# The GLU product of a hybrid layer turned and moved ahead of three filter taps, and one PSUM sum copied out between two roundings

## The chip, the cores and the metric

The kernel runs on the eight cores of one Trainium2 chip. Every core holds 64 of the 512 tokens, and the cores do not speak to each other, so each runs its own copy of one program. The metric is the device time of the slowest core in microseconds (us); less is better.

## What is computed

One layer of a diffusion backbone over 512 latent tokens and 256 context tokens, 1024 channels wide, in fp32. A single projection of the modulated, normalised tokens feeds three branches and their gates: latent attention, a bidirectional S5 state-space layer, and an order-2 Hyena long convolution by FFT. Each branch goes through a matrix to 1024 channels, the three are gated and summed, `w_out` follows, and then a SwiGLU block of 2816 hidden channels. The change touches the ends of two branches:

```python
def s5_glu(y, w_glu):
    y = jax.nn.gelu(y)
    return y * jax.nn.sigmoid(y @ w_glu.astype(jnp.float32))

    y = v
    for o, g in enumerate((g1, g2)):
        y = g * long_conv(y, filt[:, o, 0], filt[:, o, 1], bias[o])
```

In the first, `y` has 64 own tokens and 512 channels on each core and `w_glu` is 512 x 512. In the second, each core computes the long convolutions of all 512 tokens in two halves of 256 channels (the second order needs all of the first), and keeps only its own tokens at the end.

## The kernel before

The program is written by hand for each engine: a TensorE (PE) block, a ScalarE (ACT) block, a VectorE (DVE) block, a GpSimd (POOL) block and a SyncE (SP) block. The order within each block is the order of the text, and the engines meet at counting semaphores. `bank(b, n, o)` is n fp32 columns of PSUM bank b. `open_(b, name)` makes PE wait until bank b has been emptied, `close(ins, which, name)` lets others wait for the product, and `taken[name]` is the emptying of its bank. The last statement of three of the blocks before the stretch of the change is `phase_end(3)`, at which all engines wait for each other.

**The stretch behind phase 3** (PE lines 956 to 1003) has the end of the S5 branch in it and the filters of the first convolution. The filter taps come as four tiles, `taps(0, 0)` to `taps(0, 3)`: each is a few small matmuls into bank 5 (L977, L979, L980). DVE multiplies each by a window in `tap_tile(0, t)`, which writes `tw` and frees bank 5 for the next tile, and `tap_fold(0, k)` turns two tiles into sums and differences (`sd`, `tw`). ACT rounds the folded tiles to `y_hi` (L1156), POOL subtracts to get `y_lo` (L2143), and then PE takes the filter's spectra (`filter_spectrum`, L556 to L558). With four matmuls for each of four output tiles, `glu` (L961) computes the GLU's projection transposed, channels on partitions, from `ygT`, which ACT made by Gelu (L1446) from DVE's `yT`. ACT's sigmoid of it goes into `tmp[0]` (L1449), DVE multiplies it with `ygT` into `bT[1]`, and `branch(1, 4)` (L563) takes that through the branch's matrix into bank 4. `warm(f)` is a one-element activation that loads a function's table. `folded(b, n, x, w, first, last)` multiplies the same 64-column stationary tile with two moving tiles, one for each half of the partitions.

```python
def folded(b, n, x, w, first, last):
    for hf in range(2):
        ins = pe.matmul(PS[half(hf), 512 * b:512 * b + n], x, w[hf], start=first, stop=last)
    return ins
```

**The loop over four convolutions** (`it` 0 to 3; the first order of both halves of the channels, then the second order) follows. For each, PE takes the spectra of the signal (`signal_spectra`), DVE multiplies them with the filter's, ACT and POOL round the products to `y_hi` and `y_lo`. For `it` 0 and 1 an inverse transform follows into banks 6 and 7, which ACT copies to `parts` and which DVE turns into the signal of `it` 2 and 3 (`next_signal`; ACT rounds its two tiles into `u_hi`, DVE subtracts to get `u_lo`). For `it` 2 and 3 PE makes only the own tokens' sum in bank 6 (`("c", it)`, L1047), ACT copies it to `ysum`, PE folds it (L1055) into bank 7, and DVE multiplies it into `bT[0]`. Between them PE computes adaLN rows by `ada(v, 5)` (L563, four chunks of 1 MB of weights each), and DVE adds their bias in `ada_out`.

**Weights** come through SP (L2321) in 1 MB chunks, most into five slots `plain`, the late ones also into slots `late_plain` that become free in the loop; SP's order is worked out from the order in which PE uses and frees the slots. The GLU's weights are one such chunk, and its slot is the one into which the first adaLN chunk behind it goes.

Of the kernel before, what the change touches and what calls it, by code (L numbers as in the profile page):

```python
# [26 lines left out]
P = 128  # L27
# [62 lines left out]
def build(nc, a, out):  # L90
# [3 lines left out]
    with ctx:  # L94
# [21 lines left out]
        def bank(b, n=512, o=0):  # L116
            return PS[:, 512 * b + o:512 * b + o + n]
# [393 lines left out]
        def _(pe):  # L511
# [443 lines left out]
            def glu():  # L955
                c, w = plain_chunk()
                pe.wait_ge(s["ygT"], 1)
                open_(4, "glu")
                for n in range(4):
                    for k in range(4):  # L960
                        ins = pe.matmul(bank(4, TO, n * TO), w[:, k, n * P:(n + 1) * P], ygT[:, k, :],  # L961
                                        start=(k == 0), stop=(k == 3))
                close(ins, "glu", "glu")
                ends["plain", c] = ends["glu"]


            def taps(it, t):
# [25 lines left out]
                close(spectrum(filter_bank(it, j), f[0:2], f[2:4], j), "hy", ("G", it, j))  # L993

            taps(0, 0)
            taps(0, 1)
            glu()
            taps(0, 2)
            taps(0, 3)
            pe.wait_ge(s["s5o"], 1)  # L1000
# [119 lines left out]
        def _(act):  # L1120
# [30 lines left out]
            def phase_end(k):  # L1151
                act.drain().then_inc(s_phase, 1)  # L1152
                act.wait_ge(s_phase, 3 * k)
# [283 lines left out]
            act.wait_ge(s["psteps"], 1)  # L1437
            load_filter(1)
            act.wait_ge(s["ul0"], 2)
            phase_end(3)  # L1440


            load(own_raw[:, :, :, :], a["dft_own"].rearrange("(j p) x t -> p j x t", p=P), "own")
            warm(ACT.Gelu_apprx_tanh)
            act.wait_ge(s["yT"], 1)
            after().activation(ygT[:, :, :], yT[:, :, :], ACT.Gelu_apprx_tanh).then_inc(s["ygT"], 1)  # L1446
            warm(ACT.Sigmoid)
# [32 lines left out]
            for it, (half_, o) in enumerate(CONVS):  # L1480
# [9 lines left out]
                if it < 3:  # L1490
                    for j in range(3 if it == 0 else 0, 4):
                        filter_out(it + 1, j)
                if it in (1, 2):

                    for t in range(2):
                        act.wait_ge(s["ut"], 2 * (it - 1) + t + 1)
                        copy(u_hi[it - 1][:, t::2, :], tmp[t][:, :].rearrange("p (x c) -> p x c", x=2)).then_inc(s["uth"], 1)
                if o == 0:
                    for t in range(2):
                        wait(act, ends[("c", it, t)])  # L1500
                        if it:
                            act.wait_ge(s["ut"], t + 1)
                        copy(parts[t][:, :], bank(6 + t)).then_inc(bank_free[6 + t], 1)
                        wait(act, taken["c", it, t])
                        act.drain().then_inc(s["qs"], 1)
                else:
                    wait(act, ends["c", it])
                    copy(ysum[:, :], bank(6, HC)).then_inc(bank_free[6], 1)
                    wait(act, taken["c", it])
                    act.drain().then_inc(s["ys"], 1)  # L1510
                if it == 2:

                    for hf in range(2):
# [45 lines left out]
        def _(dve):  # L1559
# [440 lines left out]
            def filter_phase(it, j):  # L2000
# [12 lines left out]

            tap_tile(0, 0)
            tap_tile(0, 1)
            tap_fold(0, 0)

            dve.wait_ge(s["ygT"], 1)
            dve.wait_ge(s["sig"], 1)
            tt(bT[1][:, :, :].rearrange("p n t -> p (n t)"), ygT[:, :, :].rearrange("p n t -> p (n t)"), tmp[0][:, 0:HC],  # L2020
               ALU.mult).then_inc(s["s5o"], 1)
            tap_tile(0, 2)
            tap_tile(0, 3)
            tap_fold(0, 1)
# [31 lines left out]
            for it, (half_, o) in enumerate(CONVS):  # L2056
# [27 lines left out]
                if it < 3:  # L2084
                    for j in range(4):
                        filter_phase(it + 1, j)
                if it in (0, 2):
                    ada_out((0, 3)[it // 2], 5)
                if it in (1, 2):
                    dve.wait_ge(s["ytl"], 4 * (it + 1))  # L2090
                    next_signal(it - 1)
                dve.wait_ge(s["ytl"], 4 * (it + 1))
                if o:
                    wait(dve, ends["e", half_])
# [373 lines left out]
```

## Time and profile before

| | us |
|---|---|
| three runs | 648.87, 651.5, 652.53 |
| median | 651.5 |
| the profiled execution's own time | 649.97 |
| its span, slowest core (core 5) | 648.2 |
| spans of the eight cores | 641.1 to 648.2 |
| PE busy in it | 508.6 |
| DVE busy in it | 336.6 |
| ACT busy in it | 189.3 |
| POOL busy in it | 171.3 |

Times in the profile count from the first instruction of the core's span. A row of the timeline gives the start, the length, the engine, the line of the kernel, the operation, output and inputs, how often it occurs, and in brackets how long the engine had been idle before it and what ended the wait. fp32 matmuls show as two records each, so "x32" are 16 matmuls of the program; PEld is TensorE's loading of the stationary tile.

### The profile page before, as it was taken

What the parts mean: (1) busy time and instruction counts of PE and PEld (TensorE: products, weight loads), DVE (VectorE), ACT (ScalarE), POOL (GpSimd) and SP (SyncE); (2) the same over time, 40 slices, a digit from 0 to 9 for tenths busy, and PEclk for the clock granted to TensorE, in tenths of its full rate; (3) what the DMA queues carried; (4) which work ended last, traced back from release to release, by engine and by line L of the source; (5) the groups of instructions that cost most, each with busy time, mean ns of one, the idle gap of its engine ahead of it and who ended that gap; (6) DMA issues with size and microseconds to landing.
All of it is one profiled execution on the core that took longest, in us unless ns stands there. A gap on an engine that the chain in (4) does not pass through costs nothing.

```text
span 648.2 us, 7775 instructions; the slowest of 8 cores (641.1 to 648.2 us)
## 1 busy us (share of the span) xinstructions
PE 508.6 (78%) x2693; PEld 323.8 (50%) x2693; DVE 336.6 (52%) x616; ACT 189.3 (29%) x276; POOL 171.3 (26%) x244
## 2 busy tenths in 40 slices
PE   1763999787997947977889688789589596699894
PEld 1612877676565413476534374368575463233331
DVE  1689661545275344349899833884848762200101
ACT  3346223323352444255660021231131312100200
POOL 0019880000000880067685011231302320000000
PEclk9985999967999867979978757688669779788777
DMA  8999139201740410222888935090211999999992
GB/s 244 342 327 304 44 67 127 65 2 38 211 131 0 143 65 1 65 83 56 266 244 296 336 112 213 13 318 1 65 66 50 310 315 341 346 334 337 327 354 75
DMA packets 39298, 113.96 MB, mean 176 GB/s; under 512 B 2329, under 2 KB 13209, under 8 KB 35676
## 3 DMA queue, kind: packets, MB, share of 16 engines
q1 hardware_dynamic: 35168, 102.64, 49.1%
q10 hardware_dynamic: 4092, 10.83, 6.9%
q8 instruction: 21, 0.34, 0.2%
q14 instruction: 17, 0.14, 0.1%
HBM read 111.63 MB, written 0.26 MB: 173 GB/s over the span
## 4 chain that ended last, share of the span: by engine, by line
PE 48%; DVE 32%; DMA 6%; issue 5%; ACT 4%; SPq 2%; DVEq 1%; POOL 1%; ACTq 1%; POOLq 0%
PE PS L563 16%; DVE tmp L1579 6%; PE PS L556 6%; DMA first_plain<-in_ada_w 5%; PE PS L557 5%; PE PS L558 5%; DVE sz L1579 4%; DVE tw L1579 2%; PE PS L977 2%; PE PS L699 2%; DVE sw L1579 1%; DVE sw L1919 1%; PE PS L783 1%; PE PS L980 1%; DVE sd L1579 1%
## 5 line engine op out<-in xcount | busy, mean ns | idle before, releaser
L2143 POOL TENSOR_TENSOR y_lo<-tw,y_hi 128x1024 fp32r<-128x1024 f32 x8 | 19.3, 2414 | 104.7 <-ACT y_hi L1156 104.7
L563 PE MATMUL PS<-late_plain,mT 128*64 128x512 f32 (+1 forms) x184 | 44.5, 650 | 1.7 <-ACTq L1528 1.7
L563 PE MATMUL PS<-plain,silx 128*64 128x512 f32 x128 | 36.3, 729 | 3.7 <-DMA plain<-in_ada_w 2.7
L556 PE MATMUL PS<-h_hi,whi 128*128 128x512 f32 x80 | 33.2, 415 | 6.6 <-DVE wlo L1582 6.6
L1582 DVE TENSOR_TENSOR wlo<-raw,whi 128x1024 fp32r<-128x1024 f32 (+1 forms) x14 | 19.0, 1360 | 31.6 <-ACT whi L1149 30.7
L557 PE MATMUL PS<-h_lo,whi 128*128 128x512 f32 x80 | 32.2, 403 | 0.0
L558 PE MATMUL PS<-h_hi,wlo 128*128 128x512 f32 x80 | 32.1, 401 | 0.0
L2214 POOL MEMSET cbd<- 128x2048 f32 x1 | 1.8, 1804 | 113.0 <-ACTq L1152 113.0
L2143 POOL TENSOR_TENSOR y_lo<-tmp,y_hi 128x512 fp32r<-128x512 f32 x16 | 20.4, 1277 | 41.9 <-ACT y_hi L1156 41.9
L563 PEld LDWEIGHTS PS<-late_plain,mT 128*64 128x64 f32 x184 | 14.4, 155 | 30.6 <-issue 28.3
L1579 DVE TENSOR_TENSOR gF<-PS,gF 128x512 f32<-128x512 f32 (+1 forms) x3 | 1.9, 647 | 49.4 <-PE PS L563 48.9
L1579 DVE TENSOR_TENSOR tmp<-PS,Gs 128x512 f32<-128x512 f32 (+1 forms) x36 | 23.8, 660 | 6.7 <-PE PS L558 2.3
L556 PE MATMUL PS<-y_hi,fw_hi 128*128 128x256 f32 x64 | 20.8, 324 | 8.1 <-POOL y_lo L2143 8.1
L556 PE MATMUL PS<-whi,h_hi 128*128 128x512 f32 x32 | 13.9, 433 | 14.4 <-issue 13.0
L1149 ACT ACTIVATE whi<-raw 128x1024 fp32r<-128x1024 f32 (+1 forms) x14 | 14.2, 1015 | 34.6 <-DMA raw<-in_w_in 31.8
L1579 DVE TENSOR_TENSOR tw<-PS,plain 128x512 f32<-128x512 f32 x16 | 11.1, 692 | 25.0 <-PE PS L980 24.3
L563 PEld LDWEIGHTS PS<-plain,silx 128*64 128x64 f32 x128 | 10.6, 161 | 26.8 <-issue 21.3
L1156 ACT ACTIVATE y_hi<-tmp 128x512 fp32r<-128x512 f32 x16 | 10.1, 632 | 44.8 <-DVE tmp L1579 25.6
L599 PE MATMUL PS<-ones,sqc 128*128 128x1 f32 x56 | 12.3, 353 | 13.4 <-DVE sqc L1579 13.4
L1156 ACT ACTIVATE y_hi<-tw 128x1024 fp32r<-128x1024 f32 x8 | 8.5, 1059 | 46.3 <-DVEq L1997 46.2
L1579 DVE TENSOR_TENSOR tmp<-tmp 128x256 f32<-128x256 f32 (+1 forms) x38 | 20.1, 529 | 2.9
L563 PE MATMUL PS<-plain,ho 128*64 128x512 f32 x96 | 21.5, 600 | 0.0
(415 smaller groups left out, 1328.1 us busy)
## 6 DMA issues: line engine op xcount, KB each, us to landing
plain<-in_ada_w SPq DMA_DIRECT2D x21, 1024.0 KB, 11.1
plain<-in_w_in SPq DMA_DIRECT2D x15, 1024.0 KB, 16.8
late_plain<-in_ffn_w_gu SPq DMA_DIRECT2D x13, 1024.0 KB, 22.6
raw<-in_w_in SPq DMA_DIRECT2D x12, 512.0 KB, 6.2
late_plain<-in_ffn_w_down SPq DMA_DIRECT2D x6, 1024.0 KB, 23.8
plain<-in_ffn_w_down SPq DMA_DIRECT2D x5, 1024.0 KB, 23.2
late_plain<-in_ffn_w_gu SPq DMA_DIRECT2D x6, 768.0 KB, 25.1
plain<-in_window SPq DMA_DIRECT2D x4, 1024.0 KB, 10.5
```

Of the source, the lines that this page charges most:

```text
L556: pe.matmul(o, w[0], x[0], start=first, stop=False)
L557: pe.matmul(o, w[0], x[1], start=False, stop=False)
L558: return pe.matmul(o, w[1], x[0], start=False, stop=last)
L563: ins = pe.matmul(PS[half(hf), 512 * b:512 * b + n], x, w[hf], start=first, stop=last)
L599: ins = pe.matmul(bank(0, 1, (KT + 1) * i + t), sqc[i % 2][:, 0, t0:t0 + P], ones[:, 0:1], start=True, stop=True)
L699: ins = pe.matmul(bank(b, 2 * NCH, 2 * NCH * j), uch2[:, 2 * i + j].rearrange("c s m -> c (s m)"), const("ORDER", NCH), start=True, stop=True)
L977: pe.matmul(bank(5, HC), x[:, f0:f0 + P], w[0], start=True, stop=(t > 0))
L1149: after().activation(whi[i][:, 0:kt * n], raw[i][:, 0:kt * n], ACT.Copy).then_inc(s_hi, 1)
L1156: return after().activation(o, i, ACT.Copy)
L1579: return after().tensor_tensor(o, x, y, op)
L1582: return after().tensor_tensor(o, x, hi_.bitcast(F32), ALU.subtract)
L2143: return pool.tensor_tensor(o, x, y, op)
```

## The change

The GLU product now has the 64 tokens of `ygT` as its stationary tile and 256 columns of weights moving, for both halves of the channels: eight matmuls in place of sixteen. Its result has tokens on partitions, so behind the sigmoid two transposes turn it back into bank 1 (`glu_turned`), and DVE multiplies from there. On PE the product stands behind `taps(0, 0)`, the transposes behind `taps(0, 1)`. On DVE the multiplication stands ahead of `tap_fold(0, 0)`. ACT loads the Gelu table before the end of phase 3. In the loop, for `it` 2, ACT copies the own tokens' sum between the two roundings to `u_hi`, and DVE adds the adaLN bias behind `next_signal` instead of ahead of it.

```diff
@@ TensorE
                 open_(4, "glu")
-                for n in range(4):
-                    for k in range(4):
-                        ins = pe.matmul(bank(4, TO, n * TO), w[:, k, n * P:(n + 1) * P], ygT[:, k, :],
-                                        start=(k == 0), stop=(k == 3))
+                for k in range(4):
+                    ins = folded(4, HC, ygT[:, k, :], (w[:, k, 0:HC], w[:, k, HC:W5]), k == 0, k == 3)
                 close(ins, "glu", "glu")
                 ends["plain", c] = ends["glu"]
+
+            def glu_turned():
+                pe.wait_ge(s["sig"], 1)
+                open_(1, "sgT")
+                for i in range(2):
+                    ins = pe.transpose(bank(1, P, i * P), tmp[0][:, i * P:(i + 1) * P], ident)
+                close(ins, "glu", "sgT")
...
             taps(0, 0)
+            glu()
             taps(0, 1)
-            glu()
+            glu_turned()
             taps(0, 2)
@@ ScalarE
             act.wait_ge(s["ul0"], 2)
+            warm(ACT.Gelu_apprx_tanh)
             phase_end(3)
...
             load(own_raw[:, :, :, :], a["dft_own"].rearrange("(j p) x t -> p j x t", p=P), "own")
-            warm(ACT.Gelu_apprx_tanh)
             act.wait_ge(s["yT"], 1)
...
+                def sum_out():
+                    wait(act, ends["c", it])
+                    copy(ysum[:, :], bank(6, HC)).then_inc(bank_free[6], 1)
+                    wait(act, taken["c", it])
+                    act.drain().then_inc(s["ys"], 1)
+
                 if it in (1, 2):
                     for t in range(2):
                         act.wait_ge(s["ut"], 2 * (it - 1) + t + 1)
                         copy(u_hi[it - 1][:, t::2, :], tmp[t][:, :].rearrange("p (x c) -> p x c", x=2)).then_inc(s["uth"], 1)
+                        if (it, t) == (2, 0):
+                            sum_out()
...
-                else:
-                    wait(act, ends["c", it])
-                    copy(ysum[:, :], bank(6, HC)).then_inc(bank_free[6], 1)
-                    wait(act, taken["c", it])
-                    act.drain().then_inc(s["ys"], 1)
+                elif it == 3:
+                    sum_out()
@@ VectorE
             tap_tile(0, 1)
+
+            wait(dve, ends["sgT"])
+            o, x = (v[:, :, :].rearrange("p (h i) t -> p i h t", h=2) for v in (bT[1], ygT))
+            tt(o, x, bank(1, 2 * P).rearrange("p (i h t) -> p i h t", i=2, h=2), ALU.mult).then_inc(bank_free[1], 1)
+            wait(dve, taken["sgT"])
+            dve.drain().then_inc(s["s5o"], 1)
             tap_fold(0, 0)
-
-            dve.wait_ge(s["ygT"], 1)
-            dve.wait_ge(s["sig"], 1)
-            tt(bT[1][:, :, :].rearrange("p n t -> p (n t)"), ygT[:, :, :].rearrange("p n t -> p (n t)"), tmp[0][:, 0:HC],
-               ALU.mult).then_inc(s["s5o"], 1)
             tap_tile(0, 2)
...
-                if it in (0, 2):
-                    ada_out((0, 3)[it // 2], 5)
                 if it in (1, 2):
                     dve.wait_ge(s["ytl"], 4 * (it + 1))
                     next_signal(it - 1)
+                if it in (0, 2):
+                    ada_out((0, 3)[it // 2], 5)
```

TensorE behind the last product of the S5 layer, before (`w_0` are the filter's weights, `hidn` and `hidr` its hidden layer forward and turned, `plain` the weight slots):

```order
L977 MATMUL PS<-w_0_188,hidn 128x256 [waits bank_free5,in_w3_0,phase]
L979 MATMUL PS<-w_0_188,hid_61 128x256
L980 MATMUL PS<-w_0_188,hidn 128x256
L977 MATMUL PS<-w_0_188,hidr 128x256 [waits bank_free5]
L980 MATMUL PS<-w_0_188,hidr 128x256
L961 MATMUL PS<-ygT,plain_75 128x64 [waits bank_free4,s_ygT,plain_in2]
L961 MATMUL PS<-ygT,plain_75 128x64 x15
L977 MATMUL PS<-w_0_188,hidn 128x256 [waits bank_free5]
```

And with the change, at the same place:

```order
L982 MATMUL PS<-w_0_188,hidn 128x256 [waits bank_free5,in_w3_0,phase]
L984 MATMUL PS<-w_0_188,hid_61 128x256
L985 MATMUL PS<-w_0_188,hidn 128x256
L563 MATMUL PS<-plain_75,ygT 64x256 [waits bank_free4,s_ygT,plain_in2]
L563 MATMUL PS<-plain_75,ygT 64x256 x7
L982 MATMUL PS<-w_0_188,hidr 128x256 [waits bank_free5]
L985 MATMUL PS<-w_0_188,hidr 128x256
L968 MATMUL PS<-cst,tmp_56 128x128 [waits bank_free1,s_sig]
L968 MATMUL PS<-cst,tmp_56 128x128
L982 MATMUL PS<-w_0_188,hidn 128x256 [waits bank_free5]
```

The product has moved ahead of the second tile of taps and has half as many matmuls, four times as wide; the two transposes stand where it was.

VectorE between the second and the third tile of taps, before:

```order
L1579 TENSOR_TENSOR tw_194<-PS,plain_76 128x512 [waits pe_hy]
L1579 TENSOR_TENSOR sd<-tw_194 128x512 [waits bank_free5]
L1579 TENSOR_TENSOR sd<-tw_194 128x512
L1579 TENSOR_TENSOR tw_194<-sd 128x2x256 [waits dve_chain]
L1579 TENSOR_TENSOR tw_194<-sd 128x2x256
L1579 TENSOR_TENSOR bT_67<-ygT,tmp_56 128x256 [waits s_sig,s_ygT]
L1579 TENSOR_TENSOR tw_195<-PS,plain_76 128x512 [waits pe_hy]
```

And with the change:

```order
L1590 TENSOR_TENSOR tw_194<-PS,plain_76 128x512 [waits pe_hy]
L1590 TENSOR_TENSOR bT_67<-ygT,PS 128x2x2x64 [waits bank_free5,pe_glu]
L1590 TENSOR_TENSOR sd<-tw_194 128x512 [waits bank_free1]
L1590 TENSOR_TENSOR sd<-tw_194 128x512
L1590 TENSOR_TENSOR tw_194<-sd 128x2x256 [waits dve_chain]
L1590 TENSOR_TENSOR tw_194<-sd 128x2x256
L1590 TENSOR_TENSOR tw_195<-PS,plain_76 128x512 [waits pe_hy]
```

The four operations of the fold now stand between the GLU's multiplication and the third tile.

ScalarE in `it` 2 of the loop, before, from the first rounding to `u_hi`:

```order
L1156 ACTIVATE u_hi_192<-tmp_56 128x2x256 [waits s_ut]
L1156 ACTIVATE u_hi_192<-tmp_57 128x2x256 [waits s_ut]
L1156 ACTIVATE ysum<-PS 128x256 [waits pe_hy]
L1163 DMA xoF<-in_x_own 64x512 [waits bank_free6]
L1163 DMA nfF<-in_norm_ffn 64x512
```

And with the change:

```order
L1162 ACTIVATE u_hi_192<-tmp_56 128x2x256 [waits s_ut]
L1162 ACTIVATE ysum<-PS 128x256 [waits pe_hy]
L1162 ACTIVATE u_hi_192<-tmp_57 128x2x256 [waits bank_free6,s_ut]
L1169 DMA xoF<-in_x_own 64x512
L1169 DMA nfF<-in_norm_ffn 64x512
```

The copy of the sum now stands ahead of the second rounding.

## Rows read from the trace of the kernel before

**Rows 1.** Span and mean granted TensorE clock of core 3; DMA share by fortieths, page's core 5.
```profile
core 3: 648.0 us, clock 0.832
...
DMA  8999139201740410222888935090211999999992
```

**Rows 2.** Chain that ended last, core 5, behind phase 3: start, us, what.
```profile
378.33 7.01 PE PS L961 x32
...
388.20 1.22 PE PS L977 x2
389.42 0.87 PE PS L980 x2
...
390.31 0.70 DVE tw L1579
...
395.39 2.35 POOL y_lo L2143
```

**Rows 3.** Timeline of ACT and DVE, core 5, 374 to 387 us.
```profile
374.65 0.42 ACT L1446 ACTIVATE ygT<-yT 128x256 f32<-128x256 f32 x1
...
375.52 0.69 DVE L1579 TENSOR_TENSOR tw<-PS,plain 128x512 f32<-128x512 f32 x1 [3.18 <-PE PS L980]
...
379.16 1.46 DVE L1579 TENSOR_TENSOR sd<-tw 128x512 f32<-128x512 f32 x2
...
385.44 0.39 ACT L1449 ACTIVATE tmp<-PS 128x256 f32<-128x256 f32 x1 [8.81 <-PE PS L961]
...
385.97 0.42 DVE L1579 TENSOR_TENSOR bT<-ygT,tmp 128x256 f32<-128x256 f32 x1 [3.85 <-ACTq L1451]
```

**Rows 4.** Timeline of the weight loads, core 5: GLU, and one pair in `branch(1, 4)`.
```profile
378.26 6.90 PEld L961 LDWEIGHTS PS<-ygT,plain 128*128 128x128 f32 x32 [0.65 <-issue]
...
391.97 0.24 PEld L563 LDWEIGHTS PS<-plain,bT 128*64 128x64 f32 x2 [0.62 <-issue]
```

**Rows 5.** Timeline of PE, core 5: four transposes, and a 64-column product without halves.
```profile
45.61 1.12 PE L622 MATMUL PS<-cst,tmp 128*128 128x128 f32 x4 [0.81 <-ACTq L1198]
...
209.64 6.66 PE L749 MATMUL PS<-plain,ho 128*64 128x256 f32 x16 [0.78 <-ACTq L1152]
```

**Rows 6.** Chain, core 5, later tiles of taps.
```profile
399.67 0.74 PE PS L977 x2
...
400.94 0.53 PE PS L980 x2
```

**Rows 7.** Stretches of core 5, then of core 2: from:to, us, busy by engine, clock, DMA.
```profile
372.00:393.00 21.00, 18.71 (x58) 13.06 (x60) 8.50 (x14) 4.83 (x7) 2.34 (x1) 0.51 0.34 118
394.00:413.00 19.00, 13.48 (x71) 9.82 (x67) 9.60 (x17) 5.51 (x7) 5.03 (x2) 0.81 0.46 166
...
394.50:401.00 6.50, 6.50 (x21) 5.15 (x21) 2.07 (x4) 1.33 (x2) 0.00 (x0) 0.50 0.65 255
```

**Rows 8.** Timeline of PE: adaLN product of core 5; first spectrum and adaLN product, core 2.
```profile
415.57 1.98 PE L563 MATMUL PS<-plain,silx 128*64 128x512 f32 x4 [0.97 <-issue]
...
392.66 0.42 PE L556 MATMUL PS<-y_hi,fw_hi 128*128 128x256 f32 x1 [2.19 <-POOL y_lo L2143]
...
412.24 2.79 PE L563 MATMUL PS<-plain,silx 128*64 128x512 f32 x5 [0.96 <-issue]
```

**Rows 9.** Timeline of core 5 around the own tokens' sum of `it` 2.
```profile
518.72 0.63 ACT L1156 ACTIVATE u_hi<-tmp 128x512 fp32r<-128x512 f32 x1 [2.42 <-DVE tmp L1579]
519.43 0.39 ACT L1156 ACTIVATE ysum<-PS 128x256 f32<-128x256 f32 x1
...
519.91 1.11 PE L1055 MATMUL PS<-cst,ysum 128*128 128x64 f32 x4 [3.45 <-ACTq L1510]
...
518.72 1.48 DVE L1582 TENSOR_TENSOR u_lo<-tmp,u_hi 128x512 fp32r<-128x512 f32 x2
...
521.20 0.29 DVE L1579 TENSOR_TENSOR bT<-PS,g2c 128x128 f32<-128x128 f32 x1 [1.00 <-PE PS L1055]
```

**Rows 10.** Waits of core 3 from 540 us on: us in total, times, longest.
```profile
PE PS L563 <- DMA late_plain<-in_ffn_w_down: 1.4, 4, 0.7
```

## The prediction

> **What bounds the kernel now.** I read the spans of the cores first. Core 5 is the slowest with 648.2 us and core 3 stands beside it with 648.0 us [rows 1], so a gain counts only if both have it. Then the chain that ended last, from phase 3 on. It runs over TensorE and VectorE in turns: the second tile of taps, the GLU product with 7.01 us, the third tile, a VectorE multiplication that frees bank 5, the fourth tile (1.22 and 0.87 us), another multiplication at 390.31, a fold, a rounding, and POOL's subtraction that ends at 397.74 us [rows 2]. The GLU itself is not what the chain wants here. It stands in the queue between two tiles of taps, and the taps behind it are what VectorE waits for. The timeline beside it shows VectorE idle for 3.85 us ahead of its multiplication for the GLU [rows 3].
>
> In the loop the chain passes the own tokens' sum of `it` 2: ScalarE's second rounding, its copy of the sum, TensorE's fold of 1.11 us, and only then the next signal's spectra [rows 9]. The weights of the last product come through a DMA stream without a pause from about 518 us (the row of 9s), and on core 3 TensorE waits for it, 1.4 us in four waits [rows 1, 10]; on core 5 it doesn't.
>
> **The change, part by part.** All prices are core 5's, at the low clock (1.2 GHz, granted 0.50) in which this stretch runs from 372 to 393 us [rows 7].
>
> *GLU product turned.* Before, 32 passes took 7.01 us, and the weight loads were busy for 6.90 us of it [rows 2, 4]: each pass moved only 64 columns behind a load of 128. Now there are eight matmuls of 256 columns in halves. The nearest row is `branch(1, 4)`, the same form with 512 columns: one matmul after another comes 0.62 + 0.24 = 0.86 us apart [rows 4]. Half the columns make 0.43 us, eight of them 3.4 us. That is the value that I take. The upper bound is the 64-column product of 256 moving columns that has no second half beside it, 6.66 us for eight matmuls [rows 5].
>
> In rows 4 the loading is 0.24 us of the 0.86, and 0.86 is what two halves of 512 columns need at 1.2 GHz, so nothing of the load shows. The Trainium skill ("TensorE: Matmul & The Clock Gate", Part 3 on packing small matmuls) says that a weight load overlaps a running matmul only if it goes to another row group. Both halves here use all 128 rows, so by that rule eight loads of 0.24 us would be added, 1.9 us, and the term below would shrink from 2.0 to 0.1 us. The row speaks against it.
>
> *Order of the taps.* From the end of the first tile, 375.4 us, the path before was 14.9 us to the multiplication at 390.31. Now: product 3.4; second tile of taps 2.1 (as 1.22 + 0.87 in rows 2); VectorE's multiplication by the window 0.8 with its handover; its GLU multiplication 0.42 and two handovers, 0.6; the fold, two steps of 1.46 us and their gaps, 3.1 [rows 3]; the third window multiplication 0.8; the fourth tile of taps 2.1. That is 12.9 us. **Gain 2.0 us.** The third tile of taps (2.1) now runs under the fold and costs nothing. If the fold were gone, it would be next.
>
> *What lies beside it.* The sigmoid (0.39 us, rows 3) runs under the second tile of taps, with 1.6 us to spare. The two transposes cost 2 x 0.28 = 0.56 us (four take 1.12 us, rows 5) and run under VectorE's window multiplication, with 0.2 us to spare; past that, each late tenth is on the path. `branch(1, 4)` needs 8 x 0.86 = 6.9 us from 388.3 us and is done at 395.2, before POOL's subtraction at 395.8, so its cover holds by 0.6 us. The first rounding to `y_hi` can start at 385.4 us, no later than now, when the sigmoid occupies ScalarE until 385.83 [rows 3].
>
> *Gelu table early.* Gelu began at 374.65 and took 0.42 us, so it ended 0.3 us before the first tile of taps did, at 375.4 [rows 3]. The load before it is off the path with or without the move: **0**. Without the move the 0.3 us would be all the cover that the product, now first in line, has.
>
> *The sum between the roundings.* TensorE's fold started at 519.91 after 3.45 us of idling, so the sum was complete at 516.46 [rows 9]. ScalarE was idle for 2.42 us ahead of its second rounding, from 516.30 on. The copy of 0.39 us fits there, TensorE folds from about 517.0 to 518.1, and the spectra wait only for VectorE's `u_lo`, which ends at 518.72 + 1.48 = 520.20. They start at 520.25 in place of 521.02. **Gain 0.8 us**; between 0 (VectorE or ScalarE later than now) and 1.1 (the whole fold). The 0.7 us of adaLN bias that goes behind `next_signal` meets VectorE's idle 1.00 us ahead of 521.20, and was hidden under POOL before, so **0**; bank 5, which it frees later, is wanted only for the last gate, some 8 us on.
>
> *The sum.* Core 5: 2.0 + 0.8 = 2.8 us, span 645.4. Core 3: the weight stream starts from marks that lie behind the first gain and ahead of the second, so it moves by 2.0 us, and the 0.8 is lost in waits for it: span 646.0. The slowest core falls by 648.2 - 646.0 = 2.2 us. The profiled execution's 649.97 becomes 647.8; it stands 1.5 us below the median of 651.5, and against that I predict 651.5 - 2.2 = **649.3 us**.
>
> **The rivals.**
>
> *1. The clock comes back early.* Before, TensorE shows busy from 378 to 385 us and the clock still stays at 0.50 until 393, with weight loads filling the time. Behind the change the array streams wide columns from 372.5 us through taps, product and taps. At 1.95 GHz a pair of taps takes 0.74 + 0.53 = 1.27 us against 2.09 [rows 6, 2]; the two tiles on the path give 1.6 us more. Core 3 then falls by 3.6 us and so does the slowest: 648.2 - 644.4 = 3.8, so 647.7 us. Against it: the wait behind the third tile of taps may pull the clock down again.
>
> *2. The clock comes back late.* That wait is TensorE's idle time under the fold, from the third tile's end at 383.8 us to 386.2, 2.4 us, where there were two shorter ones, each as long as a window multiplication (0.8 us). On core 2 the clock was at 0.50 from 394.5 to 401 while the filter's spectra ran [rows 7], and from the first spectrum to the adaLN product it took 412.24 - 392.66 = 19.6 us, where core 5 took 415.57 - 397.74 = 17.8 [rows 2, 8]: 1.8 us for one such stretch. Then the gain is 0.4 and the time 651.1 us. The same page of the Trainium skill, in "Why this matters for your kernels", advises to keep TensorE continuously busy and to avoid idle gaps between bursts of matmuls. That the 11 busy us of the old queue did not raise the clock in this trace shows that busy in the profile's sense is not all of it, and makes me give this rival less than half of the forecast.
>
> *3. Slower than before.* The same place, but the low clock holds for the whole 17.8 us of spectra and taps. At 1.8 us for 6.5 that is 4.9 us against 2.8 gained: 2.1 us slower, 653.6 us. It decides the sign from about 10 us of low clock in that stretch. For it: every core shares the same new gap. Against it: the spectra are dense work, and in rows 7 the low stretch on core 2 ended within them.
>
> *4. The halves don't overlap at 256 columns.* Then the product costs 6.66 us [rows 5], 3.3 more: 1.1 us slower, 652.6 us. Speaks against it that they do at 512.
>
> *5. The end doesn't follow.* If the weight stream keeps its place, core 3 keeps its 648.0 us: 0.2 us, so 651.3 us. Against it: its first chunks wait for slots that TensorE frees behind the first gain.
>
> **How the numbers follow.** Forecast 0.47, rival 1 0.20, rival 2 0.17, rival 3 0.06, rival 4 0.05, rival 5 0.05. A measurement of this kernel tells about 0.5%, 3.3 us, from no change; the three runs spread by 3.7 us. The range goes from rival 1 less 0.9 us of scatter, 646.8, to 652.2, which takes in rivals 2 and 5 and most of the scatter above them, and leaves out rivals 3 and 4 and the tail of rival 1. Faster by over 0.5% (below 648.2) is two thirds of rival 1 (0.14), a fifth of the forecast (0.10) and 0.02 of the rest: 0.26. Slower by over 0.5% is half of rival 3 and scatter of rivals 2 and 4: 0.05. The rest is 0.69.
>
> **What the changed profile would show.** The first step is right if TensorE's GLU product takes 3.3 to 3.6 us at granted 0.50, and wrong near 6.7. The order is right if VectorE's fourth window multiplication starts 13 us behind the end of the first tile (it was 14.9) and if the third tile of taps ends before the fold. The transposes are covered if VectorE's GLU multiplication waits under 0.1 us. The second part is right if the fold of the sum ends before `u_lo` does, and the spectra of `it` 3 start within 0.1 us of it. The clock between 384 and 412 us, core by core, tells rivals 1, 2 and 3 apart, by the time from the first filter spectrum to the adaLN product: 17.8 us or less, 19.6, or above 22. Longer waits of TensorE for `w_down` on core 3 would show the tail. The prediction as a whole is wrong if the slowest core gains more than 4 us or nothing, with these steps in place: then something outside of them moved.

## The result and the profile after

Twenty runs of the kernel before have a median of 651.4 us, twenty of the changed kernel 648.3 us (644.5 to 653.1). The ratio is **0.9962**, with a 95% interval of 0.9944 to 0.998: 2.5 us faster, 1.3 to 3.6. The ratio leaves out the slow runs, in which the cores of one die show a lower clock and the time is longer, while the medians are of all runs. The forecast was 2.2 us faster and 649.3 us. In a later comparison, e9 below, the same kernel came to 0.9968 (0.994 to 0.9996).

The first lines of the page, and the spans and clocks by core:

```profile
span 649.9 us, 7748 instructions; the slowest of 8 cores (637.7 to 649.9 us)
...
core 0: 640.8 us, clock 0.887
...
core 6: 649.9 us, clock 0.828
```

This execution's span, 649.9 us, is not shorter than the 648.2 us before [rows 1]. Single executions scatter by more than the change is worth, so below I compare stretches, as means over the eight cores. The clocks differ too: the mean over the cores is 0.865 here and 0.839 in the trace before, and in the stretch of the change the high level is 1.00 here on every core, where six of the eight had 0.81 before. Part of what this one execution gains may come from that. In e9 the mean clocks are 0.843 for the change and 0.838 for the kernel before, and the ratio is the same.

**The chain that ended last, core 6, from the GLU product on** (start, us, what), the answer to [rows 2]:

```profile
378.96 3.61 PE PS L563 x16
382.57 0.89 PE PS L982 x2
383.46 0.45 PE PS L985 x2
383.93 0.70 DVE tw L1590
384.72 0.43 DVE bT L1590
...
388.39 0.70 DVE tw L1590
389.13 1.22 PE PS L982 x2
390.35 0.87 PE PS L985 x2
391.24 0.70 DVE tw L1590
...
396.31 2.35 POOL y_lo L2155
```

The product takes 3.61 us in place of 7.01. VectorE's fourth window multiplication, at 391.24, starts 12.3 us behind the end of the first tile (378.96); it was 14.9 us. The fold lies between 384.72 and 388.39 as planned, and the third tile of taps is no longer on the chain. But the second tile took 1.34 us, the fourth 2.09: the clock was up for one and down again for the other. The stretches of core 6 show it (from:to, us, busy by engine, clock, DMA):

```profile
376.00:383.00 7.00, 6.88 (x23) 3.96 (x24) 1.11 (x2) 2.23 (x4) 0.00 (x0) 0.52 0.71 216
383.00:386.50 3.50, 2.39 (x10) 1.24 (x8) 2.22 (x4) 0.06 (x1) 0.00 (x0) 0.99 0.78 248
386.50:393.30 6.80, 4.17 (x10) 1.92 (x12) 4.25 (x7) 1.06 (x1) 2.35 (x1) 0.50 0.07 27
393.30:400.10 6.80, 3.94 (x23) 1.96 (x20) 1.57 (x3) 1.69 (x2) 2.34 (x1) 1.00 0.41 109
400.10:407.00 6.90, 6.90 (x23) 5.33 (x22) 2.07 (x4) 1.37 (x2) 0.00 (x0) 0.51 0.88 351
```

Before, all eight cores stayed at 0.50 without a break from 371 to 375 us until 388 to 393 [rows 7]. Now every core has part of the stretch at 0.81 or 1.00. Core 7 is the best case (timeline of PE):

```profile
375.31 1.95 PE L563 MATMUL PS<-plain,ygT 128*64 128x256 f32 x16
...
383.56 1.22 PE L982 MATMUL PS<-w,hidr 64*128 64x256 f32 x2 [3.33 <-DVE tw L1590]
```

There the product takes 1.95 us, and the wait under the fold 3.33 us, longer than my 2.4 because the third tile of taps ahead of it is faster. From the first spectrum to the adaLN product cores 0, 1, 3 and 7 take 17.4 to 17.5 us and core 5 16.8, but cores 2, 4 and 6 take 20.2, 19.4 and 19.3: the forecast, rival 1 and rival 2 stand side by side in one execution. Core 6 has rival 2 and is the slowest, but it is also the last to start its first tile of taps, at 376.12 us. Core 4 has rival 2 as well, starts at 368.09 us and ends at 640.8, so the slow spectra alone don't make the slowest core.

**The sum in `it` 2**, timeline of core 6, the answer to [rows 9]:

```profile
516.07 0.92 DVE L1590 TENSOR_TENSOR tmp<-parts 128x256 f32<-128x256 f32 x2
516.84 0.38 ACT L1162 ACTIVATE ysum<-PS 128x256 f32<-128x256 f32 x1
...
517.32 0.66 PE L1061 MATMUL PS<-cst,ysum 128*128 128x64 f32 x4 [0.56 <-ACTq L1503]
...
518.77 1.48 DVE L1593 TENSOR_TENSOR u_lo<-tmp,u_hi 128x512 fp32r<-128x512 f32 x2
...
520.30 0.58 PE L556 MATMUL PS<-u_hi,fw_hi 128*128 128x256 f32 x1 [2.33 <-DVE u_lo L1593]
```

The copy and the fold lie ahead of `u_lo`, and the spectra start 0.05 us behind it.

**By stretch**, means over the cores in us, with the kernels of the next section. A: first tile of taps to first filter spectrum. B: from there to the adaLN product. C: first tile to VectorE's first multiplication of a signal spectrum (A and more). D: sum's first product to the spectra of `it` 3. The last column but one counts the cores with B of 19 us or more.

| kernel | A | B | C | D | B >= 19 | ratio to before (95%) |
|---|---|---|---|---|---|---|
| before | 24.5 | 17.9 | 46.2 | 7.92 | 1 | 1 |
| change | 21.1 | 18.2 | 43.2 | 6.98 | 3 | 0.9962 (0.9944, 0.998) |
| e9, the change again | 22.0 | 18.8 | 44.6 | 6.98 | 4 | 0.9968 (0.994, 0.9996) |
| e1, first part alone | 21.3 | 18.4 | 43.6 | 7.92 | 2 | 0.9967 (0.994, 0.9994) |
| e2, second part alone | 24.6 | 17.9 | 46.4 | 6.98 | 1 | 0.997 (0.9938, 1.0002) |
| e3, old form, new place | 25.7 | 18.7 | 48.2 | 6.98 | 3 | 1.0006 (0.998, 1.0032) |
| e5, halves apart | 22.6 | 17.8 | 44.2 | 6.98 | 0 | 0.9964 (0.9944, 0.9985) |
| e6, half of the branch early | 20.2 | 19.8 | 43.8 | 6.98 | 8 | 0.9985 (0.9962, 1.0008) |
| e7, filler ahead of the spectra | 24.0 | 17.7 | 45.6 | 6.98 | 0 | 0.9997 (0.9974, 1.0021) |
| e8, late delay | 21.3 | 17.3 | 42.3 | 10.29 | 0 | 1.0022 (0.9997, 1.0048) |
| e4, fold under the product | 20.1 | 18.2 | 42.1 | 6.99 | 3 | 0.9918 (0.9887, 0.9949) |
| e10, next taps early | 20.9 | - | 38.4 | 6.99 | - | 0.9889 (0.9842, 0.9935) |

In C the change gains 3.0 us in one execution and 1.6 in the other. e1 and e2 ran on the same chip, and e2 leaves this stretch as it was before: between them it is 2.8 us. What was expected of e9:

> The changed kernel itself, beside the others of this group. From the earlier comparison: ratio 0.9962 (0.9944 to 0.998); first tile of taps to first spectrum 21.1 us as a mean, 7.0 us from the sum's product to the spectra of it 3. Were the ratio above 0.999, the first comparison would have been luck.

### The profile page after: what moved, and what is told of

It is laid out like the page before. It is cut to its first block, busy times and chain, and to the rows that moved or that the text cites. A ratio compares the mean times of both kernels' runs of the same rounds, so it can differ in the third digit from the quotient of the medians.

```text
span 649.9 us, 7748 instructions; the slowest of 8 cores (637.7 to 649.9 us)
## 1 busy us (share of the span) xinstructions
PE 510.3 (79%) x2679; PEld 318.8 (49%) x2679; DVE 334.6 (51%) x616; ACT 188.9 (29%) x276; POOL 171.2 (26%) x244
## 4 chain that ended last, share of the span: by engine, by line
PE 52%; DVE 21%; DMA 8%; ACT 7%; issue 5%; SPq 2%; ACTq 2%; POOL 1%; DVEq 1%; POOLq 0%
PE PS L563 19%; DVE tmp L1590 6%; PE PS L556 6%; PE PS L557 5%; PE PS L558 5%; DMA first_plain<-in_ada_w 5%; DVE tw L1590 3%; DMA plain<-in_ada_w 2%; DVE sd L1590 2%; DMA uch<-us 1%; PE PS L783 1%; PE PS L699 1%; PE PS L982 1%; SPq L2333 1%; PE PS L815 1%
## 5 line engine op out<-in xcount | busy, mean ns | idle before, releaser
L563 PE MATMUL PS<-late_plain,mT 128*64 128x512 f32 (+1 forms) x184 | 47.9, 691 | 1.7 <-ACTq L1539 1.7
L2155 POOL TENSOR_TENSOR y_lo<-tw,y_hi 128x1024 fp32r<-128x1024 f32 x8 | 19.3, 2416 | 104.0 <-ACT y_hi L1162 104.0
L563 PE MATMUL PS<-plain,silx 128*64 128x512 f32 x128 | 34.3, 694 | 6.9 <-DMA plain<-in_ada_w 6.0
L1593 DVE TENSOR_TENSOR wlo<-raw,whi 128x1024 fp32r<-128x1024 f32 (+1 forms) x14 | 18.2, 1300 | 29.7 <-ACT whi L1155 28.8
L556 PE MATMUL PS<-y_hi,fw_hi 128*128 128x256 f32 x64 | 20.7, 323 | 9.4 <-POOL y_lo L2155 9.4
L563 PEld LDWEIGHTS PS<-plain,silx 128*64 128x64 f32 x128 | 10.4, 159 | 28.8 <-issue 20.2
L599 PE MATMUL PS<-ones,sqc 128*128 128x1 f32 x56 | 12.3, 353 | 14.1 <-DVE sqc L1590 14.1
L563 PE MATMUL PS<-plain,ho 128*64 128x512 f32 x96 | 22.8, 631 | 0.0
L556 PE MATMUL PS<-u_hi,fw_hi 128*128 128x256 f32 x64 | 20.8, 325 | 2.3 <-DVE u_lo L1593 2.3
## 6 DMA issues: line engine op xcount, KB each, us to landing
plain<-in_ada_w SPq DMA_DIRECT2D x21, 1024.0 KB, 11.4
plain<-in_w_in SPq DMA_DIRECT2D x15, 1024.0 KB, 16.6
```

What stands on the lines that cost most here:

```text
L556: pe.matmul(o, w[0], x[0], start=first, stop=False)
L599: ins = pe.matmul(bank(0, 1, (KT + 1) * i + t), sqc[i % 2][:, 0, t0:t0 + P], ones[:, 0:1], start=True, stop=True)
L1593: return after().tensor_tensor(o, x, hi_.bitcast(F32), ALU.subtract)
L2155: return pool.tensor_tensor(o, x, y, op)
```

## The experiments

**One part alone (e1, e2).** e1 is the change less this, e2 is before with this:

```diff
+                        if (it, t) == (2, 0):
+                            sum_out()
...
-                if it in (0, 2):
-                    ada_out((0, 3)[it // 2], 5)
                 if it in (1, 2):
...
+                if it in (0, 2):
+                    ada_out((0, 3)[it // 2], 5)
```

> The change without its second part: the own tokens' sum is copied behind both roundings again and the adaLN bias stands ahead of the next signal. Theory (the first part carries the gain, and it is handed on to the end): from the first tile of taps to the first filter spectrum 21.1 us as a mean of the cores (the change's value, before 24.5), from the sum's first product to the spectra of it 3 7.9 us (as before; with the change 7.0), and in all 1.7 to 2.5 us faster than before, ratio 0.9962 to 0.9975. Rival (the two parts need each other, or the second carries it): the first stretch is as short, but the ratio is within 0.999 to 1.001.

> The kernel before with the second part alone: copy of the sum between the two roundings, adaLN bias behind the next signal. Theory (most cores wait for the weight stream at the end, whose start this part does not move): the stretch from the sum's first product to the spectra of it 3 falls from 7.9 to 7.0 us on every core, and of that 0 to 0.4 us reaches the end: ratio 0.9994 to 1.000. Rival (the end follows TensorE): the whole 0.9 us reaches it, ratio 0.9986.

The stretches came as expected. In the time, e1 at 0.9967 carries the gain of the change; e2's interval holds both theories and settles nothing.

**Form against order (e3, e5).** e3 keeps the order and takes the old 32 passes; e5 keeps the form and turns the loops:

```diff
-                for k in range(4):
-                    ins = folded(4, HC, ygT[:, k, :], (w[:, k, 0:HC], w[:, k, HC:W5]), k == 0, k == 3)
+                for hf in range(2):
+                    for k in range(4):
+                        ins = pe.matmul(PS[half(hf), 512 * 4:512 * 4 + HC], ygT[:, k, :], w[:, k, hf * HC:(hf + 1) * HC],
+                                        start=(k == 0), stop=(k == 3))
```

> The change with its order, but the GLU product in the old form: 32 passes of 64 columns, no transposes, 7.0 us at 1.2 GHz. Theory (the form gains, by 3.4 us of product and by wide columns that let the clock come back): the product takes 7.0 us, the clock stays at 0.50 until about 390 us, and from the first tile of taps to the first filter spectrum it takes 24.5 + 1.6 = 26.1 us, because the product stands ahead of the second tile and is no longer beside VectorE's work: 1.6 us slower than before less 0.8 for the sum's part, ratio 1.000 to 1.0025. Rival (the order gains and the form does not matter, or the clock follows busy time of any kind): the clock is back by 385 us and the stretch takes 22 to 23 us.

> The change with the two column halves of the GLU product one behind the other in place of in turns (the same eight matmuls of 256 columns). Theory (the gain of the form is that two halves run at the same time): 0.83 us a matmul at 1.2 GHz, 6.6 us for the product where the change takes 3.6, and the first tile of taps to the first spectrum takes 21.1 + 3.0 = 24 us as a mean: the whole gain of the first part is gone, ratio to before 1.000 to 1.001. Rival (the gain comes from 16 passes of weights fewer, whatever the halves do): the product takes 3.6 us and the ratio is the change's, 0.996.

e3, core 0: a row of PE's timeline, and the stretch around it by windows.

```profile
372.25 7.09 PE L961 MATMUL PS<-ygT,plain 128*128 128x64 f32 x32
```

```profile
369.80:393.70 23.90, 20.74 (x62) 13.27 (x63) 9.15 (x14) 4.43 (x7) 2.35 (x1) 0.50 0.27 85
```

The old form takes 7.09 us and the clock stays at 0.50 for 23.9 us, though TensorE is busy for 20.7 of them. On all eight cores it is at 0.50 from 376 to 388 us, and C is 2.1 us longer than before. So the order gains nothing without the form. The ratio, 1.0006, is where the theory put it.

e5, core 0, and beside it the product with its halves in turns at the same clock of 0.81 (from e6, core 4):

```profile
370.20 3.43 PE L961 MATMUL PS<-plain,ygT 128*64 128x256 f32 x16
```

```profile
371.27 2.33 PE L563 MATMUL PS<-plain,ygT 128*64 128x256 f32 x16
```

The halves do overlap at 256 columns: 2.33 against 3.43 us. At 0.50 no core ran the whole product apart, so the 6.6 us weren't seen. The theory's time fell all the same: C is within what the two executions of the change show, and the ratio is the change's. The clock was up for all of the product on two cores and rose in it on the others (4.5 to 4.9 us), and no core had a slow B. So the overlap makes the product shorter, but these runs don't show that the time hangs on it.

**Which wait pulls the clock down (e6, e7).** e6 fills the wait under the fold with half of `branch(1, 4)`, e7 the wait ahead of the spectra with matmuls that are written over:

```diff
             taps(0, 2)
-            taps(0, 3)
+            used_by(s["hs"], 2)
             pe.wait_ge(s["s5o"], 1)
-            branch(1, 4)
+            open_(4, ("branch", 1))
+            for k in range(4):
...
+                if k == 2:
+                    taps(0, 3)
+                ins = folded(4, T, bT[1][:, k, :], (w[:, k % 2, 0:T], w[:, k % 2, T:D]), k == 0, k == 3)
...
```

```diff
                     if k % 2 == 0:
                         c, w = plain_chunk()
+                    for n in range(extra if k == 0 else 0):
+                        folded(b, T, x(0), (w[:, 0, 0:T], w[:, 0, T:D]), True, True)
...
-                own_product(b, ("branch", j), lambda k: bT[j % 2][:, k, :], 4)
+                own_product(b, ("branch", j), lambda k: bT[j % 2][:, k, :], 4, extra=5 * j % 10)
```

> The change with the first half of branch(1, 4) between the third and the fourth tile of taps, so that TensorE works where it waited under the fold: 3.4 us of work at 1.2 GHz, 2.1 us at 1.95. Theory of the prediction (that wait is what pulls the clock down over the spectra on three cores): 17.5 to 18.2 us from the first spectrum to the adaLN product on seven or eight cores; up to the first spectrum 21 to 22 us, since the half is longer than the wait at the low clock by 1 us; ratio to before 0.993 to 0.996. Rival (it is the wait of some 4 us ahead of the spectra): that wait grows by 2 us, and 19 us or more are seen on three cores or more; ratio 0.996 to 0.998.

> The change with five pairs of matmuls whose result is written over, ahead of branch(1, 4): 4.3 us of TensorE work at 1.2 GHz, 2.7 us at 1.95, so that TensorE works up to the first spectrum. Nothing that the output needs is changed. Theory (the wait under the fold pulls the clock down): the clock within the spectra falls on as many cores as with the change, three, where it takes 19.3 us and more from the first spectrum to the adaLN product. Rival (the wait ahead of the spectra does it): 18.2 us or less on all eight. In both, a core at the low clock has its first spectrum up to 3.6 us later, since 4.3 + 6.9 us don't fit in the 7.6 us; cores at 1.95 GHz have it unmoved. Ratio to before 0.996 to 1.001.

e6, core 4, PE's timeline and windows:

```profile
389.52 0.58 PE L556 MATMUL PS<-y_hi,fw_hi 128*128 128x256 f32 x1 [5.75 <-POOL y_lo L2165]
```

```profile
386.30:393.10 6.80, 3.58 (x14) 3.26 (x15) 0.00 (x0) 1.85 (x3) 2.34 (x1) 0.50 0.64 186
```

e7, core 4, the same two views:

```profile
379.42 11.26 PE L563 MATMUL PS<-plain,bT 128*64 128x512 f32 x36
```

```profile
376.70:383.60 6.90, 6.19 (x14) 2.41 (x16) 4.12 (x6) 1.25 (x2) 2.35 (x1) 0.50 0.01 2
383.60:404.00 20.40, 18.67 (x90) 11.41 (x86) 7.99 (x14) 4.76 (x7) 3.23 (x2) 0.81 0.46 155
```

With the wait under the fold filled, the spectra were slow on all eight cores; with the other one filled, on none, though the clock still fell at the fold (376.7 to 383.6 above). The mechanism of rival 2, as I wrote it, had the wrong wait. The low clock that the fold's wait brings is spent in `branch(1, 4)`, where nobody waits. That slow branch shortens the wait ahead of the spectra. Where the clock is up in the branch, TensorE then waits longer for POOL, and the clock falls over the spectra. I counted this over all kernels here but e10, 104 cores. With a wait of 3.2 us or more ahead of the spectra, all 11 cores had a B of 19 us or more; with 2.3 to 3.0 us, 13 of 22; with a shorter one, 3 of 71. The nine exceptions waited 2.5 to 2.8 us and have B between 16.6 and 17.5 us; four of them are in e8. So a long wait there brings the slow spectra, but in the range where most of the change's cores lie it doesn't decide alone, and what else does stays open. e5, e8 and e12 have no slow core either, without a filler, so e7 by itself would show little. Neither edit pays: e6 loses in B what A gains, e7 delays the spectra by its filler.

**Does the end follow (e8).**

```diff
-                    for j in range(4):
+                    for j in (0, 1, 2, 3) * (3 if it == 2 else 1):
```

> The change with the own tokens' product of it 2 done three times over (each pass starts its sum anew, so the result stays): 6.9 us more of TensorE work behind the start of the weight stream. From its first matmul to the spectra of it 3 it then takes 12.1 us in place of 7.0. Theory (the end follows TensorE where TensorE does not wait for weights, and runs show no waits of over 1.5 us at 1.95 GHz): nearly the whole 5.1 us reaches the end, ratio to before 0.9962 + 0.0078 = 1.004. Rival (as in the prediction for core 3, the weight stream sets the end, and what is gained or lost behind its start is taken up by waits): ratio 0.996 to 0.999, so that the second part's 0.9 us was worth nothing either.

D grew by 3.3 us, less than the 5.1 forecast: that took 3.44 us for each pass of the product, a time at the low clock, and the clock came back within the longer product (on core 7 at 507.1 us, 2.9 us behind its start). The ratio rose from the change's 0.9962 to 1.0022, which is 3.9 us, uncertain by some 2, so most of this delay reaches the end.

But the delay lies ahead of the stream's start, and not behind it as the expectation has it. SyncE issues the chunk that opens the stream when the product ends. First core 6 of the change, whose product starts at 513.32 us, then two rows of core 7 of e8:

```profile
516.79 0.37 SPq L2333 DMA_DIRECT2D late_plain<-in_w_out  x1
```

```profile
504.22 0.58 PE L1053 MATMUL PS<-y_hi,own_ft 128*128 128x256 f32 x1 [5.38 <-POOL y_lo L2155]
...
511.52 0.37 SPq L2333 DMA_DIRECT2D late_plain<-in_w_out  x1
```

The issue comes 3.5 us behind the product's start in the change and 7.3 in e8. The longer product moved the stream along with TensorE, so e8 can't tell whether time won behind the stream's start reaches the end. Only e2 asks that, and its interval is too wide. In the change's own trace TensorE does wait for weights where its clock is at 1.00 (core 3, 560 to 640 us at 0.95; before it was at 0.80), the answer to [rows 10]:

```profile
PE PS L563 <- DMA late_plain<-in_ffn_w_down: 4.5, 4, 1.7
...
PE PS L563 <- DMA plain<-in_ffn_w_down: 2.6, 3, 1.2
```

Cores 0 to 5 wait 7.1 to 10.7 us. Cores 6 and 7, at 0.77 and 0.78, don't wait at all, and core 6 is the one that ends last.

**The two steps priced at nothing (e11, e12).** e11 and e12 are the change with

```diff
-            warm(ACT.Gelu_apprx_tanh)
             phase_end(3)
...
+            warm(ACT.Gelu_apprx_tanh)
             act.wait_ge(s["yT"], 1)
```

```diff
+                if it in (0, 2):
+                    ada_out((0, 3)[it // 2], 5)
                 if it in (1, 2):
                     dve.wait_ge(s["ytl"], 4 * (it + 1))
                     next_signal(it - 1)
-                if it in (0, 2):
-                    ada_out((0, 3)[it // 2], 5)
```

> The change with Gelu's table loaded behind phase 3 again, as before. The prediction costs the move at nothing: Gelu began at 374.65 and ended 0.3 us ahead of the first tile of taps. Theory: the GLU product starts right behind the first tile, with a gap under 0.05 us. Rival: TensorE waits for ygT there; then the early load was worth that gap.

> The change with the adaLN bias (0.7 us of VectorE) ahead of the next signal again. The prediction costs this move at nothing, because POOL's subtraction hid it before. Theory: 7.0 us from the sum's product to the spectra of it 3 on all cores, as in the change. Rival: VectorE begins the next signal 0.7 us late and the stretch takes 7.6 us.

e11, core 0, the product in PE's timeline:

```profile
370.80 3.43 PE L563 MATMUL PS<-plain,ygT 128*64 128x256 f32 x16 [0.81 <-issue]
```

e12, core 1, VectorE's timeline in the next signal:

```profile
512.10 0.42 DVE L1590 TENSOR_TENSOR tmp<-parts 128x256 f32<-128x256 f32 x1
512.95 0.42 DVE L1590 TENSOR_TENSOR tmp<-parts 128x256 f32<-128x256 f32 x1 [0.43 <-issue]
```

In e11 the rival is right: the late table costs a wait of 0.8 to 1.1 us on five cores, those at a high clock in the first tile, and nothing on the three others. In e12, with the adaLN bias first, D is 7.4 us on all eight cores in place of 7.0. The rival comes nearer in time, but not by its reason: the next signal begins on time, 0.1 us behind the sum's first product, after a wait for POOL of 1.51 us (2.24 in the change). Instead VectorE pauses for 0.43 us between its first two additions of the second tile. It does so in before, e1 and e12 on every core, and in the change and e2 on none (516.07, x2 without a gap, above). The profile names no releaser for the pause. Why the bias brings it stays open.

**A better order (e4, e10).** In e4 the product stands behind the second tile, and VectorE's GLU multiplication (whose wait the diff shows) behind its third window multiplication:

```diff
             taps(0, 0)
-            glu()
             taps(0, 1)
-            glu_turned()
+            glu()
             taps(0, 2)
+            glu_turned()
             taps(0, 3)
...
             tap_tile(0, 1)
-            wait(dve, ends["sgT"])
...
             tap_fold(0, 0)
             tap_tile(0, 2)
+            wait(dve, ends["sgT"])
...
             tap_tile(0, 3)
```

> The change with another order: the turned product behind the second tile of taps, the transposes behind the third, VectorE folds first, multiplies the third tile by its window and then does the GLU multiplication. So the fold (3.1 us) runs under the product, and TensorE has no wait of over 1 us until the fourth tile. Theory (path of taps and fold, as in the prediction): at the low clock from the end of the first tile to VectorE's fourth window multiplication 2.1 + 3.4 + 2.1 + 0.8 + 2.1 = 10.5 us (before 14.9, the change 12.3 to 12.9), so the stretch to the first spectrum takes 20.1 us at the low clock on every core, and 17 to 18 where the clock comes back; the change's low clock within the spectra (19.4 us from first spectrum to the adaLN product on three cores) should go to two cores or fewer, since the wait under the fold is gone. In all 1.0 to 3.5 us faster than the change: ratio to before 0.991 to 0.995. Rival (the low clock comes from the wait of 7 us ahead of the spectra and not from the one under the fold): the stretch to the first spectrum is as short, but the spectra take 19.4 us on as many cores as before or more, and the ratio stays at 0.995 to 0.997.

Chain of e4, core 5:

```profile
375.22 3.61 PE PS L563 x16
378.83 1.15 PE PS L982 x2
379.98 0.87 PE PS L985 x2
380.87 0.70 DVE tw L1590
381.62 1.22 PE PS L982 x2
382.83 0.87 PE PS L985 x2
383.78 0.70 DVE tw L1590
```

The fold has left the chain; the fourth multiplication starts 11.4 us behind the first tile's end (372.4) at the low clock, where 10.5 was expected. A is 20.1 us as a mean, and e4 is **0.9918** (5.3 us, interval 3.3 to 7.4). Slow spectra remain on three cores: their wait ahead of them is 3.2 to 3.3 us, on the other five 1.8 to 1.9. The rival's account of the clock was right, its time wrong.

e10 is e4 with work of `it` 1 moved ahead of the spectra:

```diff
+            taps(1, 0)
+            taps(1, 1)
             for j in range(4):
                 filter_spectrum(0, j)
-                taps(1, j)
+                if j < 2:
+                    taps(1, j + 2)
...
+            next_taps(1, 0)
+            next_taps(1, 1)
             for t in range(4):
                 filter_phase(0, t)
```

> The kernel with the fold under the product (ratio 0.9918), and in it the first two tiles of taps of it 1, their window multiplications and their fold moved ahead of the filter's spectra, the other two behind the first and the second spectrum. Theory (VectorE bounds the stretch behind the spectra, and is idle for 6.4 us ahead of them, as TensorE is): 4.8 us of VectorE's work go into that idle time, so the stretch from the first spectrum to the first multiplication of it 0 takes 14.5 to 16.5 us where it took 21.3, and TensorE's work there (2.5 to 4.2 us of taps) keeps the clock up in the spectra: none or one core at 19 us or more from first spectrum to the adaLN product. Ratio to before 0.981 to 0.985. Rival (the window's chunk or the adaLN weights come too late for it): TensorE or VectorE waits for a transfer and the ratio stays at 0.990 to 0.993.

VectorE's timeline, core 1:

```profile
388.24 0.69 DVE L1593 TENSOR_TENSOR tw<-PS,plain 128x512 f32<-128x512 f32 x1 [3.78 <-PE PS L985]
...
394.23 1.04 DVE L2023 SCALAR_TENSOR_TENSOR Gs<-PS,cst,Gs 128x256 f32<-128x256 f32 x2
...
398.34 1.04 DVE L2023 SCALAR_TENSOR_TENSOR Gs<-PS,cst,Gs 128x256 f32<-128x256 f32 x2 [2.28 <-ACT Gs L1473]
```

From the first spectrum to the first multiplication of `it` 0 it takes 17.5 us as a mean (22.0 in e4), not the 14.5 to 16.5 expected: VectorE now waits for ScalarE between the phases, and the clock still falls around the start of the spectra. Beside the change on the same chip e10 is at 0.9889 against 0.9968, medians 643.8 against 649.3 us: it beats both kernels. That it beats e4 is likely by C (38.4 against 42.1 us) and not shown by the ratios, whose intervals overlap.

## Why the prediction was right, and where it was not

- **GLU product, 3.4 us:** right. 3.61 on the chain at 0.50, 1.95 at 1.00. That halves overlap at 256 columns, as they do at 512 [rows 4], is shown by e5. The rule of the Trainium skill ("TensorE: Matmul & The Clock Gate", Part 3) that a weight load overlaps a running matmul only in another row group is not borne out here: both halves use all 128 rows, and with the loads added the product would have taken 3.4 + 1.9 = 5.3 us at 0.50, where 3.61 was measured.
- **Order, 14.9 to 12.9 us:** right in kind. 12.3 us on core 6, with the second tile 0.8 us faster than summed. The term assumed one low clock throughout, and that failed: on the change's cores the clock came up for parts. C moved by 3.0 and 1.6 us where the term says 2.0, so that it lies between them is in part luck.
- **Transposes and sigmoid covered:** right. VectorE's GLU multiplication stands 0.09 us behind the window multiplication.
- **Gelu table, nothing either way:** right at the low clock, wrong at the high one, where the old place would have cost 0.8 us (e11).
- **The sum between the roundings, 0.8 us:** 0.94 measured, out of two errors. The copy alone gave 0.52 (e12): I took 521.02, the modelled end of the fold in [rows 9], for the start of the spectra, which stands at 520.78 in the trace. The adaLN bias, priced at nothing, gave the other 0.42.
- **Core 3's weight stream eats the 0.8:** open. That the stream starts ahead of this gain is right (0.02 to 0.04 us behind the product's end on every core of before, change, e2, e8 and e9). Cores whose clock is at 1.00 in the last stage wait for the stream, as the step says. The change's slowest core does not wait for it, so the rule is not shown for the core that sets the time, and e2 is too wide to price it.
- **Rivals.** Rivals 1 and 2 are not cases of the whole kernel, as I priced them, but of single cores, and both occur in one execution. The mean gain is 1.6 to 3.0 us in C and 0.94 in D, 2.5 to 3.9 in all; 2.5 was measured, with an interval of 1.3 to 3.6. How much of it the slowest core gets is not shown, as the cores start the stretch up to 8 us apart (368.09 to 376.12). That the total met the forecast is thus in part luck: the steps' errors have both signs. Rival 2 had its price right (19.3 us and more in B) and its wait wrong (e6). e7 kept TensorE busy for 11.3 us up to the spectra on core 4, and no core had slow spectra, in agreement with the advice of the Trainium skill ("TensorE: Matmul & The Clock Gate", "Why this matters for your kernels") to avoid idle gaps between bursts; but the filler cost more than it gave. Rival 3's low clock through the whole stretch was seen on no core. Its price took core 5's gain of 2.8 us; with core 3's 2.0, by which the forecast goes, it would have been 2.7 us slower and not 2.1. Rival 4 is excluded by the 3.61 us at 0.50, rival 5 by the result's interval, which ends at 0.998 where this rival asks for 0.9997.

## What to carry to other kernels

When a few tokens are multiplied by a wide matrix, keep the tokens stationary and let the columns move in two halves: it halves the product here (7.01 to 3.61 us at 0.50), and on some cores the clock came back during it. Put the product where another engine works on something that TensorE waits for next (e4). Look up what starts a weight stream before you call a delay ahead of it or behind it (e8). Price each wait of TensorE again at the high clock, since a faster stretch makes the waits behind it longer. A step "priced at nothing" needs its cover checked at both clocks.

## What the runs showed of the hardware

- In e3 the granted clock stayed at 0.50 over 23.9 us in which TensorE shows busy for 20.7, with narrow passes among them. In e7 TensorE ran wide columns from 377.4 us on, and the clock was back at 383.6.
- A wait of 5.5 to 6.4 us ahead of the spectra was followed by a slow B on eight of eight cores (e6), one of 3.2 to 3.3 on three of three (e4), one of 2.3 to 3.0 on 13 of 22, and a shorter one or none on 3 of 71.
- In the last stage the high level went by pairs of cores: from 600 to 610 us before, cores 6 and 7 were at 1.00 and the six others at 0.81; in e8 cores 4 and 5 were at 1.00 and the six others at 0.81.
- VectorE pauses for 0.42 to 0.43 us with no releaser in the profile, on all eight cores or on none, by the order of work ahead of it (e12).
